# Attention values: hi and low parts stacked as one stationary operand, the two halves of the result summed across partitions

### What is the reference?

```python
def banded_sink_attention(q, k, v, sinks):       # 16 heads of 64, 4 key/value heads, blocks of 128 tokens
    ...
    p = jnp.exp(scores - m)
    denom = jnp.sum(p, axis=-1, keepdims=True) + jnp.exp(sink - m)
    probs = (p / denom).astype(v.dtype)
    o = jnp.einsum('bnkgqs,bnskd->bnqkgd', probs, vb)      # keys of this block and of the one before
    return o.reshape(B, S, N_HEADS * HEAD_DIM)

def attention_branch(h, positions, w_in, q_norm_g, k_norm_g, sinks, w_out):
    ...
    o = banded_sink_attention(q, k, v, sinks)
    return (o * jax.nn.silu(g)) @ w_out
```

### Which lines change?

The values in DRAM and SBUF keep three groups of 64 columns per key/value head: zeros, hi, low. The pair (hi, low) is one stationary operand for the hi probabilities, the pair (zeros, hi) one for the low probabilities. Each matmul takes all four heads (512 columns) and fills a whole bank; its lower 64 partitions and its upper 64 partitions are two partial sums. ScalarE copies the upper half to partitions 0 to 63 of an SBUF buffer, VectorE adds the two into `z` in two instructions (one for each parity of head, the second writing to partitions 64 to 127), and then multiplies `z` by the gate in place. As the bank is now full, the four columns of the sums of squares move to a bank of the output projection, with a wait for it. Buffers and semaphore counts follow.

```diff
-    vs_d = internal("values_split", [NB, P, KV * 2 * 3 * HD])
+    vs_d = internal("values_split", [NB, P, KV * 3 * HD])
...
+        def cross(u):
+            act.wait_ge(o_done, u + 1)
+            wait(act, z_done, summed_until(u - 2))
+            nc.scalar.activation(under[0:HD, u % 2, :], o_ps[HD:2 * HD, :], ACT.Copy).then_inc(zhi_done, 1)
...
         for i in range(LAST + 1):
+            if 0 <= i - BEHIND < UNITS:
+                cross(i - BEHIND)
             if i < UNITS:
                 previous(i)
...
     def st_columns(s):
-        return y_ps[:, 0, 0:PER] if s == NSB - 1 else o_ps[:, 2 * P:2 * P + PER]
+        return o_ps[:, 0:PER] if s == NSB - 2 else y_ps[:, 0 if s == NSB - 1 else 1, 0:PER]
...
         def gated(u):
             m, g = u // KV, u % KV
-            dve.wait_ge(o_done, u + 1)
             if g == 0:
                 dve.wait_ge(sg_loaded[m % 2], 16 * (m // 2 + 1))
+            dve.wait_ge(zhi_done, crossed_until(u))
             wait(dve, zlo_done, u - 1)
-            nc.vector.scalar_tensor_tensor(z[:, u % 2], o_ps[:, 0:2 * P].rearrange("p (a t) -> p a t", a=2), 0.5,
-                                           sg[:, m % 2, 2 * g:2 * g + 2, :], ALU.mult, ALU.mult).then_inc(z_done, 1)
+            second = under[0:HD, u % 2, :].rearrange("p (a b t) -> p a b t", a=2, b=2)
+            for b in range(2):
+                last = nc.vector.tensor_tensor(z[b * HD:(b + 1) * HD, u % 2], pairs[0:HD, :, b, :], second[:, :, b, :], ALU.add)
+            last.then_inc(z_done, 1)
+            dve.wait_ge(z_done, summed_until(u))
+            nc.vector.scalar_tensor_tensor(z[:, u % 2], z[:, u % 2], 0.5, sg[:, m % 2, 2 * g:2 * g + 2, :],
+                                           ALU.mult, ALU.mult).then_inc(z_done, 1)
...
             pe.wait_ge(pt_done, 4 * (u + 1))
-            wait(pe, z_done, u)
+            wait(pe, z_done, summed_until(u - 1))
...
-            for slot, kinds in parts:
-                for v_part, p_part in PRODUCTS:
-                    moving = pt[:, u % 2, kinds[p_part], :].rearrange("p (a b t) -> p a b t", a=2, b=2)
-                    for parity in (0, 1):
-                        v = vs[:, slot, g, v_part, HD - parity * HD:HD - parity * HD + 2 * HD]
-                        last = nc.tensor.matmul(o_ps[:, 0:2 * P], v, moving[:, :, parity, :],
-                                                start=(i == 0), stop=(i == 6 * len(parts) - 1))
-                        i += 1
+            for i, (slot, kinds) in enumerate(parts):
+                nc.tensor.matmul(o_ps[:, :], vs[:, slot, g, HD:3 * HD], pt[:, u % 2, kinds[HI], :], start=(i == 0), stop=False)
+                last = nc.tensor.matmul(o_ps[:, :], vs[:, slot, g, 0:2 * HD], pt[:, u % 2, kinds[LO], :],
+                                        start=False, stop=(i == len(parts) - 1))
             last.then_inc(o_done, 1)
...
             if ks[0] == 0:
                 pe.wait_ge(w_loaded[c % 3], 16 * (c // 3 + 1))
                 wait(pe, x1_done, c - 1)
+                if d == 1 and c < CHUNKS - KC:
+                    wait(pe, mq_done, s)
```

More of the change, by code:

```diff
@@ L128, in qkv_stage @@
     GROUP = HEADS // KV
-    VW = 3 * HD
+    VG = 3
     TB = 2 * P
@@ L170, in qkv_stage @@
     kt = late[:, 4 * D:5 * D].rearrange("p (g a t) -> p g a t", g=KV, a=2)
-    vs = late[:, 5 * D:5 * D + KV * 2 * VW].rearrange("p (g a d) -> p g a d", g=KV, a=2)
+    vs = late[:, 5 * D:5 * D + KV * VG * HD].rearrange("p (g a d) -> p g a d", g=KV, a=VG)
     trig = squares[:, :].rearrange("p (a n r) -> p a n r", a=4, r=HALF)
@@ L348, in square @@
                     act.wait_ge(consts_set, 5)
-                nc.scalar.activation(vs[:, :, HI, HD:2 * HD].bitcast(F32R),
+                nc.scalar.activation(vs[:, :, 1, :].bitcast(F32R),
                                      proj[:, QK * HD:QKV].rearrange("p (g d) -> p g d", d=HD), ACT.Copy)
@@ L521, in low_v @@
         def low_v(n):
-            nc.vector.tensor_tensor(vs[:, :, LO, HD:2 * HD].bitcast(F32R),
+            nc.vector.tensor_tensor(vs[:, :, 2, :].bitcast(F32R),
                                     proj[:, QK * HD:QKV].rearrange("p (g d) -> p g d", d=HD),
-                                    vs[:, :, HI, HD:2 * HD], ALU.subtract).then_inc(v_lo, 1)
+                                    vs[:, :, 1, :], ALU.subtract).then_inc(v_lo, 1)
         def evict_q(n, r):
@@ L989, in attend_stage @@
         ("pt", [P, 2, 4, GROUP * P], F32R), ("sc", [P, KV, GROUP, P + 1], F32), ("pad3", [P, 4 * KB - KV * GROUP], F32),
-        ("vs", [P, 3, KV, 2, VW], F32R), ("z", [P, 2, 2, P], F32), ("keep_cur", [P, P], F32), ("pad4", [P, P], F32),
+        ("vs", [P, 3, KV, VG * HD], F32R), ("under", [P, 2, GROUP * P], F32), ("pad5", [P, 3 * KV * (6 - VG) * HD - 2 * GROUP * P], F32), ("z", [P, 2, 2, P], F32), ("keep_cur", [P, P], F32), ("pad4", [P, P], F32),
         ("sinks", [P, HEADS], F32), ("first", [P, 1], F32), ("half", [P, PER], F32), ("ones", [P, 1], F32), ("mq", [P, PER], F32),
@@ L1003, in attend_stage @@
     s_ps, tr, o_ps, y_ps = (ps[n] for n in ("s_ps", "tr", "o_ps", "y_ps"))
+    under = sb["under"]
+    pairs = o_ps[:, :].rearrange("p (a b t) -> p a b t", a=2, b=2)
     fold_ps = y_ps[:, :, :].rearrange("p b (h c n) -> p b h c n", h=2, c=GC)
@@ L1024, in chunks_ended, with summed_until, gated_until, crossed_until @@
         return [c for c in range(CHUNKS - KC) if first_slot(c) + HALVES == i]
+    def summed_until(u):
+        return 2 * u + 1
+    def gated_until(u):
+        return 2 * u + 2
+    def crossed_until(u):
+        return 2 * u + 1
+    def split_until(u):
+        return 2 * u + 2
     def exps_until(u):
@@ L1044, in load_v @@
         wait(sp, o_done, KV * (m - 1))
-        sp.dma_start(vs[:, m % 3].rearrange("p g a d -> p (g a d)").bitcast(F32), vs_d[m]).then_inc(v_loaded[m % 3], 16)
+        sp.dma_start(vs[:, m % 3].rearrange("p g d -> p (g d)").bitcast(F32), vs_d[m]).then_inc(v_loaded[m % 3], 16)
     def load_sg(sp, m):
         sp.wait_ge(ga["sg_stored"], 16 * min(m // PER + 2, NSB))
-        wait(sp, z_done, KV * (m - 1))
+        wait(sp, z_done, gated_until(KV * (m - 1) - 1))
         sp.dma_start(sg[:, m % 2].rearrange("p k t -> p (k t)"), sg_d[m]).then_inc(sg_loaded[m % 2], 16)
@@ L1215, in z_hi @@
             s, t = m // PER, m % PER
-            act.wait_ge(z_done, u + 1)
+            act.wait_ge(z_done, gated_until(u))
             wait(act, y_done, KC * (s - 1))
@@ L1309, in z_lo @@
             s, t = m // PER, m % PER
-            dve.wait_ge(zhi_done, u + 1)
+            dve.wait_ge(zhi_done, split_until(u))
             nc.vector.tensor_tensor(zt[:, s % 2, LO, 2 * g:2 * g + 2, t * P:(t + 1) * P], z[:, u % 2],
@@ L1337, in vector @@
         for i in range(LAST + 1):
[L1338 to L1341, removed]
             if 0 <= i - BEHIND < UNITS:
@@ L1355, in vector @@
                 fold_low(i)
+            s = (i - BEHIND - 1) // LAP - 2
+            if i == LAP * (s + 2) + BEHIND + 1 and s >= 0:
+                mean(dve, s)
         for c in range(CHUNKS - KC, CHUNKS):
@@ L1364, in sum_squares @@
         wait(pe, mq_done, s)
-        pe.wait_ge(z_done, min(LAP * (s + 2) + 2, UNITS))
+        if s < NSB - 2:
+            pe.wait_ge(x1_done, KC * (s + 1))
+        else:
+            pe.wait_ge(z_done, gated_until(UNITS - 1))
         if s == NSB - 1:
@@ L1408, in values @@
             parts = [(m % 3, (CUR_HI, CUR_LO))] + ([((m - 1) % 3, (PREV_HI, PREV_LO))] if m > 0 else [])
-            i = 0
-            for slot, kinds in parts:
-                for v_part, p_part in PRODUCTS:
-                    moving = pt[:, u % 2, kinds[p_part], :].rearrange("p (a b t) -> p a b t", a=2, b=2)
-                    for parity in (0, 1):
-                        v = vs[:, slot, g, v_part, HD - parity * HD:HD - parity * HD + 2 * HD]
-                        last = nc.tensor.matmul(o_ps[:, 0:2 * P], v, moving[:, :, parity, :],
-                                                start=(i == 0), stop=(i == 6 * len(parts) - 1))
-                        i += 1
+            for i, (slot, kinds) in enumerate(parts):
+                nc.tensor.matmul(o_ps[:, :], vs[:, slot, g, HD:3 * HD], pt[:, u % 2, kinds[HI], :], start=(i == 0), stop=False)
+                last = nc.tensor.matmul(o_ps[:, :], vs[:, slot, g, 0:2 * HD], pt[:, u % 2, kinds[LO], :],
+                                        start=False, stop=(i == len(parts) - 1))
             last.then_inc(o_done, 1)
@@ L1670, in value @@
             if b == 0 and c == 0:
-                act.wait_ge(at["z_done"], at["units"])
+                act.wait_ge(at["z_done"], 2 * at["units"])
                 if h == 1:
@@ L1841, in bank_free @@
             if before < 0:
-                s, need = (("cur_done", at["units"]), ("cur_done", at["units"]), ("pl_done", at["units"]), ("z_done", at["units"]))[before + 4]
```

(1 more changed line is left out.)

### What did one profiled run look like?

One profiled execution on the slowest core, in us unless ns is written; L12 is line 12 of the kernel. 1 busy time (PEld: TensorE's weight loads), 2 busy tenths in 40 slices (PEclk: granted clock), 3 DMA queues, 4 the chain that ended last, 5 costly groups with the idle time before them and its releaser, 6 DMA issues.

```text
span 1500.4 us, 20334 instructions
## 1 busy us (share of the span) xinstructions
PE 1425.4 (95%) x7240; PEld 1206.0 (80%) x7240; DVE 861.9 (57%) x1524; ACT 565.7 (38%) x1398; POOL 388.7 (26%) x551
## 2 busy tenths in 40 slices
PE   1899999999999998899999999999999999999999
PEld 1678877888778887789899898788888888888887
DVE  7777666765444448776666664525555443555522
ACT  2443433433211119876766663322213122221200
POOL 2333333321122214555555454310000100000000
PEclk9999999999999999999999999999999999999999
DMA  8655555534988788767767757731121552112142
GB/s 311 223 178 191 191 193 194 192 123 155 342 335 329 272 325 304 258 214 277 284 245 285 269 211 241 271 98 43 42 77 55 187 180 70 43 42 77 52 152 84
DMA packets 96788, 285.63 MB, mean 190 GB/s; under 512 B 10768, under 2 KB 40496, under 8 KB 87088
## 3 DMA queue, kind: packets, MB, share of 16 engines
q1 hardware_dynamic: 87760, 250.74, 46.7%
q0 software_dynamic: 8928, 33.59, 6.4%
HBM read 196.22 MB, written 88.08 MB: 189 GB/s over the span
## 4 chain that ended last, share of the span: by engine, by line
PE 72%; DMA 9%; DVE 7%; issue 5%; POOL 3%; ACT 3%; SPq 1%; POOLq 0%; DVEq 0%; ACTq 0%
PE po_f_ps L1861 23%; PE po_y_ps L1877 12%; PE at_y_ps L1431 10%; PE ga_g_ps L929 8%; PE qk_proj L663 7%; PE at_o_ps L1415 5%; PE at_s_ps L1386 3%; DMA values_split<-qk_late 3%; DMA ga_ada<-in_ada_w 2%; POOL at_pt L1150 2%; DMA po_xn<-x_mid_t 2%; PE at_tr L1397 1%; DMA ga_raw<-in_attn_w_gate 1%; POOL qk_rq L306 1%; PE qk_tr L679 1%
## 5 line engine op out<-in xcount | busy, mean ns | idle before, releaser
L1861 PE MATMUL po_f_ps<-po_ht,po_w 128*128 128x512 f32 x1536 | 348.9, 389 | 0.0
L1861 PEld LDWEIGHTS po_f_ps<-po_ht,po_w 128*128 128x128 f32 x1536 | 288.1, 188 | 60.1 <-DVE po_ht L1723 0.3
L663 PE MATMUL qk_proj<-qk_w_qkv,qk_ht 128*128 128x512 f32 x1152 | 279.0, 397 | 6.5 <-DVE qk_w_qkv L539 3.7
L663 PEld LDWEIGHTS qk_proj<-qk_w_qkv,qk_ht 128*128 128x128 f32 x1152 | 213.9, 189 | 53.2 <-issue 5.9
L1431 PE MATMUL at_y_ps<-at_zt,at_w 128*128 128x512 f32 x768 | 198.5, 400 | 3.4 <-DVE at_x L1319 3.4
L1877 PE MATMUL po_y_ps<-po_zt,po_w 128*128 128x512 f32 x768 | 174.7, 389 | 0.0
L1877 PEld LDWEIGHTS po_y_ps<-po_zt,po_w 128*128 128x128 f32 x768 | 144.1, 188 | 29.9
L1431 PEld LDWEIGHTS at_y_ps<-at_zt,at_w 128*128 128x128 f32 x768 | 138.6, 190 | 28.5 <-issue 4.2
L1710 DVE TENSOR_TENSOR po_w<-po_raw,po_w 128x1024 fp32r<-128x1024 f32 x48 | 58.8, 1225 | 128.6 <-ACT po_w L1644 128.6
L1150 POOL TENSOR_SCALAR_AFFINE_SELECT at_pt<-at_ph 128x512 fp32r<-128x512 f32 x128 | 79.4, 642 | 164.2 <-ACT at_ph L1211 162.4
L306 POOL TENSOR_TENSOR qk_rq<-qk_mq,qk_half 128x8 f32<-128x8 f32 (+1 forms) x48 | 70.2, 1463 | 177.4 <-DVE qk_mq L485 177.3
(11 more groups left out here) (169 smaller groups left out, 1958.0 us busy)
## 6 DMA issues: line engine op xcount, KB each, us to landing
at_w<-out_weight_split SPq DMA_DIRECT2D x32, 1024.0 KB, 7.5
queries_t<-qk_late SPq DMA_DIRECT2D x16, 1024.0 KB, 4.1
ga_ada<-in_ada_w POOLq DMA_DIRECT2D x64, 256.0 KB, 5.2
at_qt<-queries_t SPq DMA_DIRECT2D x16, 1024.0 KB, 7.8
ht_split<-qk_ht SPq DMA_DIRECT2D x6, 2048.0 KB, 9.6
values_split<-qk_late SPq DMA_DIRECT2D x16, 768.0 KB, 4.3
at_vs<-values_split SPq DMA_DIRECT2D x16, 768.0 KB, 5.0
qk_late<-in_ada_w SPq DMA_DIRECT2D x16, 512.0 KB, 6.0
```

What stands on the lines that cost most here:

```text
L663: last = nc.tensor.matmul(proj[:, b * BANK:(b + 1) * BANK], ht[:, s % 2, m, k, t * P:(t + 1) * P], w_qkv[:, w, k, b * BANK:(b + 1) * BANK] ...
L1861: last = nc.tensor.matmul(f_ps[:, bank(j, h), :], w[:, i % 2, a, k, :], ht[:, h, m, k, :], start=(n == 0), stop=(n == 3 * KC - 1))
```

### What were the times without the change?

| what | value |
|---|---|
| median of 3 runs | 1498.87 us (1496.95 to 1503.33) |
| the profiled execution | 1502.12 us, span 1500.4 us |
| PE busy | 1425.4 us, 95% of the span |
| DVE busy | 861.9 us, 57% |
| ACT busy | 565.7 us, 38% |
| POOL busy | 388.7 us, 26% |
| values product (L1415), PE | 744 matmuls of 256 columns, 101.7 us busy |
| projection of q, k, v (L663), PE | 1152 matmuls, 279.0 us busy, 6.5 us idle before them |
| chain that ended last | PE 72%, DMA 9%, DVE 7%, issue 5%, POOL 3%, ACT 3% |

### What was expected?

TensorE bounds the 44 later attention steps, ScalarE and VectorE the first 20; VectorE was to become the limit. Sum: 1498.9 - 20 + 10 + 1 - 1, about 1489 us; 1476 to 1504 in 8 of 10 cases.

### Faster or slower?

Change in run time: +0.57%.

| kernel | median | runs |
|---|---|---|
| before | 1502.09 us | 7 (1496.24 to 1507.28) |
| after | 1509.39 us | 7 (1507.89 to 1513.77) |

The ratio after to before is 1.0057 with a 95% interval of 1.0032 to 1.0082: the change made the kernel slower, by 5 to 12 us. Forecast was 1489 us, faster. The profiled execution of after (1513.77 us, span 1512.1 us) is the slowest of its seven, so the two traces differ by 11.7 us where the medians differ by 7.3.

A forecast was written before the change was run, and what follows sets the result against it.

The forecast's parts named there:

- VectorE's bill of a step: Second part of attention: VectorE 3.7 + 0.85 = 4.6 us, about 5.1 with waits; steps of 5.2 us, gaining 20 us.
- TensorE's gain: Values product: twelve matmuls at 1.60 us replaced by four at 0.89 us, so TensorE gains 0.7 us a step.
- The copy and additions: Second part: ScalarE has room for its 0.58 us copy; two VectorE additions of 0.42 us make VectorE the limit.
- The first part: Attention steps without output projection: ScalarE and VectorE set the pace; additions cost 0.6 to 0.8 us in some 15, 10 us.
- The strongest way to the other side: Attention: later gating closes a ring with ScalarE; steps of 5.8 us, 14 us lost in first part, about 1517 us; slower 0.14.

The follow-up runs named there:

- the new matmuls alone: Changed kernel with its four 512-column matmuls but without ScalarE's copy and the two additions, gating the first 256 columns as before; 1471.15 us, ratio 0.9805 to before.

### Why was the prediction wrong?

The attention stage runs in steps, one per unit. In its first part (20 steps) there is no output projection and ScalarE and VectorE are the fullest; in the second (44 steps) TensorE was. After the values product ScalarE now copies the upper half of the bank to SBUF, VectorE adds the halves into z in two instructions and then gates z in place; later in the step it forms the low part of z. GpSimd masks the probabilities of another unit meanwhile.

**The main cause.** The change made the gating multiplication read two SBUF tiles where it had read one PSUM and one SBUF tile. It then waits for GpSimd's instructions that read SBUF: 960 ns on average in place of 425 ns. The unchanged low part of z, now at another moment, meets the masks too: 851 ns in place of 419 ns. With gating's second operand taken from PSUM, and every other instruction in place (the gates left out), the kernel took 1479.5 us, 30 us less than the changed kernel's 1509.4 us. With masks on GpSimd that only write, it took 1480.9 us, and the same edit left the kernel before at 1501.4 us. Without the collision the change would have been a gain of some 22 us (an estimate: both kernels leave a part of the work out).

**The failed step: VectorE's bill of a step.** The prediction added two additions of 0.42 us to VectorE's 3.7 us, 4.6 us and with its waits 5.1 us, and carried the gating instruction and the low part of z over at their old durations, though the diff moves gating's input from PSUM to SBUF, and gating with what follows it to a later moment. The missing term is 0.54 us for gating and 0.43 us for the low part of z, 0.97 us a step. Not all of it adds to busy time, as the records of neighbouring instructions overlap a little when VectorE never pauses: between 690 and 890 us its busy time went from 3.7 to 5.25 us a step, by 1.5 us, of which 0.85 us are the additions and about 0.7 us the longer durations. That is more than the 5.12 us that TensorE needs, and some 0.35 us a step of waiting for ScalarE's copy come on top. A step took 5.72 us and not 5.2 us; over 44 steps 0.5 us each is 22 us. Forecast was a change of -10 us, and +7 us was measured; another 3 us of the distance to 1489 us are its starting point, the median of three runs of the kernel before (1498.9 us), where seven gave 1502.1 us.

**The long steps lose most.** Steps of 6.8 and 4.9 us alternate. In the middle of the second part gating took about 1.23 us in the long ones, where it meets GpSimd's addition of squares (1.29 us long), and about 0.77 us in the short ones, where it meets a mask.

**TensorE's gain was sized too large in a step.** The prediction had 0.7 us a step from four matmuls of 512 columns for twelve of 256, and 5.0 us for TensorE alone. With the new matmuls alone TensorE was busy all the time, and the step went from 5.64 to 5.12 us, by 0.52 us. The term that was off is the twelve old matmuls: they hold TensorE 1.43 us and not 1.60 us, as busy time divided by count takes in the end of the last record, during which the next group already runs. That this kernel as a whole gained 31 us (1501.8 to 1471.2 us), as 44 times 0.7 us would, is a coincidence: the traces show 22 us in the 43 steps and 3 us in the first part, and the rest is not located.

**The copy and additions would have been carried in the second part.** The prediction expected VectorE to become the limit at 5.2 us. Without the collision of gating the step was 5.12 us, with TensorE busy all 200 us; ScalarE's copy went into its wait for the scores, as argued. So the forecast of 5.2 us would have come close by luck: TensorE's need was put 0.1 us too low, and VectorE's was not the limit.

**The first part lost about what was said, in part by luck.** Forecast were 10 us. The stretch from the first scores to the first output-projection matmul grew from 96.0 to 103.6 us, 7.6 us. The forecast counted neither a gain of the matmuls there, 3.3 us (92.7 us with them alone), nor a collision. How the rest divides between copy, additions and collisions isn't resolved: each figure is one trace, and masks that only write, which should gain and not lose, left the first part of the kernel before at 98.0 us against 96.0 us.

**The strongest way to the other side had the size and not the main mechanism.** It was a step of 5.8 us because the later place of gating would close a ring with ScalarE. A step did take 5.72 us, but with every instruction in its place and only gating's operand taken from PSUM it fell to 5.12 us. So the durations made the difference. A ring between the two engines is there, ScalarE's square of `x` behind VectorE's addition and its copy before VectorE's next ones, but it is small: 12.2 of 200 us in the changed kernel, and 16.6 of 200 us with the operand from PSUM, where TensorE was full all the same. What the changed kernel would gain without it, no run shows.

**What the trace before held.** Two lines of it, the low part of z over the whole kernel (minimum, median, maximum in ns), and masks between 560 and 664 us (busy, mean ns):
```profile
L1311 DVE TENSOR_TENSOR at_zt<-at_z,at_zt x64: 417/419/891, 579.7 to 918.0; 128x256 fp32r<-128x256 f32 x64
```
```profile
L1150 POOL TENSOR_SCALAR_AFFINE_SELECT at_pt<-at_pl 128x512 fp32r<-128x512 f32 x38 | 30.6, 827 | 0.5 <-DVE at_pl L1296 0.5
```
Four of the 64 low parts of z took about twice the median, for one shape, and all four began inside a GpSimd instruction that reads SBUF. The masks averaged 827 ns there, and 632 ns between 690 and 890 us. Such a spread in an instruction with two SBUF inputs was the sign. The Trainium skill states the rule in "SBUF — State Buffer", section "Who interferes with whom": a VectorE instruction with two SBUF inputs contends with a GpSimd instruction that reads SBUF, and not with one that only writes it. The runs agree on both halves: with two SBUF inputs beside GpSimd's reads gating took 960 ns on average, where with one input in PSUM all 64 took 420 to 423 ns, and the low part of z took 415 to 426 ns beside masks that only write.

Left open: the collision of the low part of z was not taken away by itself. That the changed kernel's loss in the second part is the sum of both collisions and not of gating alone is argued from the durations; taking away that of gating was enough to make TensorE the limit again.

### What carries over to other kernels?

When a diff moves an operand of a VectorE instruction from PSUM to SBUF, price the instruction anew: with two SBUF inputs it may wait for whatever GpSimd reads at that moment, and here 0.42 us became 0.96 us. An instruction that only comes at another moment is to be priced anew too: the low part of z went from 0.42 to 0.85 us. Look for the tell in the trace before, a maximum far above the median for one shape, and lay GpSimd's instructions beside the place in the step where the new one will stand. With the new matmuls VectorE had 1.5 us of room in a step of 5.12 us (141 of 200 us busy); that takes 0.85 us of new work, and not 0.97 us of waiting on top.

What a group of matmuls costs is read from its first start to the first start of the group behind it (1.43 us here for twelve), not from busy time divided by count (1.60 us).

### What did the runs show of the hardware?

- VectorE, 128x256 f32, two SBUF inputs: 415 to 427 ns alone, up to 1298 ns when a GpSimd instruction that reads SBUF is under way at its start. With one input in PSUM 420 to 423 ns beside the same instructions.
- A blocked VectorE instruction ends 0.27 to 0.29 us after GpSimd's, which is less than its own 0.42 us. Short overlaps cost nothing: of the 49 divisions of the probabilities (128x256 f32, two SBUF inputs) that began inside a mask in the changed kernel, the 37 with 0.12 to 0.16 us of the mask left took 426 to 433 ns, and the 12 with 0.29 us or more left took 0.28 us more than was left. It looks as if the first 0.15 us of such an instruction don't need what GpSimd holds; that is inferred from these figures.
- The reverse happens too. In the changed kernel the 69 masks of the hi part of the probabilities that began while VectorE was in the division, the gating or the low part of z took 809 ns on average, and the other 59 took 628 to 638 ns. Between 690 and 890 us their mean was 733 ns after and 636 ns before.
- GpSimd's writing alone, 128x512 in 527 ns, didn't lengthen the low part of z (415 to 426 ns in all 64 cases, 38 of them begun inside such a write).
- Additions of 64x256, of which every second reads partitions 0 to 63 and writes partitions 64 to 127, took 402 to 421 ns, as long as 128x256 elements take.
